# Seven block products in place of eight in an up projection, on input that is normalised first, with the down projection set between them

### What is the reference?

```python
def conv_ffn(h, conv_prev, w_up, conv_w, conv_b, w_down):
    L = h.shape[1]
    up = h @ w_up
    gate, val = up[..., :D_FF], up[..., D_FF:]
    ext = jnp.concatenate([conv_prev.astype(gate.dtype), gate], axis=1)
    acc = conv_b
    for t in range(FFN_CONV):
        acc = acc + ext[:, t:t + L] * conv_w[t]
    y = (jax.nn.silu(acc) * val) @ w_down
    return y, ext[:, ext.shape[1] - (FFN_CONV - 1):]
...
    y, conv_new = conv_ffn(rmsnorm(x, g_ffn), conv_prev, w_up, conv_w, conv_b, w_down)
    return x + y, conv_new
```

### What does the change do?

A unit takes one panel, two blocks of 128 output channels by 1024 rows. With rows and tokens halved too, its 2 x 2 x 2 block products are formed with seven products (Winograd's form of Strassen's method) of 12 matmuls each in place of eight. VectorE makes four sums of weight quarters for each unit (`s1` to `s4`) and combines the products as it reads them from PSUM. Four sums and differences of input quarters (`t1` to `t4`) are made once, ahead of the first unit, from input that has already been multiplied by `rstd`. Activations are kept in groups of 2, 4, 4, 4, 4 and 4 row blocks; from the third unit on, two down products of a group stand inside each unit, and eight follow the last. Down panels take two halves of slot 2, the weight sums slot 3, and the up panels slots 0 and 1. The first two gathers of cached keys are issued near the end of this ConvFFN instead of near its start. The core of the diff:

```diff
-PANELS = 50
-CHUNKS = ((0, 8, 16), (8, 8, 28), (16, 6, 40))
...
+UNITS = NF
+CHUNK_F = (2, 4, 4, 4, 4, 4)
+CHUNK_AT = [sum(CHUNK_F[:g]) for g in range(len(CHUNK_F) + 1)]
+DOWNS = KD * len(CHUNK_F)
+DOWN_FROM = CHUNK_F[0]
+TAIL = 2 * (UNITS - DOWN_FROM)
+def downs_of(u):
+    return (2 * (u - DOWN_FROM), 2 * (u - DOWN_FROM) + 1) if u >= DOWN_FROM else ()
+FFN0 = []
+for _u in range(UNITS):
+    FFN0.append(("U", _u))
+    if downs_of(_u):
+        FFN0.append(("D", downs_of(_u)[0] // 2))
+FFN0 += [("D", _j) for _j in range(TAIL // 2, DOWNS // 2)]
+FF0 = len(FRONT)
+L0 = FF0 + len(FFN0)
...
+def unit_operands(u):
+    d = [("D", j) for j in downs_of(u)]
+    return [("a11", u), ("a12", u)] + d[:1] + [(s, u) for s in ("s1", "s2", "s3", "s4")] + d[1:] + [("a22", u)]
...
+    if F0 <= n < F1:
+        return OPERANDS[n][1][0] in ("s1", "s3") or OPERANDS[n][1] == ("a12", 0)
+    return PANEL_OF[n] < 4 or PANEL_OF[n] > L0 or n in (F0 - 2, F0 - 1)
...
+        b_src = {"b11": h11, "b21": h21, "b22": h22, "t1": by_block(Ef[:, T_AT:T_AT + B4K]), "t2": by_block(Ef[:, T_AT + B4K:T_AT + 2 * B4K]),
+                 "t3": h12, "t4": h21}
...
+            def up_product(n, bank, b):
+                low_ready(pe, n)
+                for k in range(4):
+                    for a, hs in ((0, (b_hi[b], b_lo[b])), (1, (b_hi[b],))):
+                        for x in hs:
+                            last = mm(PS[:, bank, 0:HALF], part(n, a, 512)[:, P * k:P * k + P], x[:, k, :],
+                                      start=(k == 0 and a == 0 and x is hs[0]), stop=(k == 3 and a == 1))
+                done(n, last)
...
+            def down_product(d):
+                n, g = AT["D", d], d // KD
+                nf = CHUNK_F[g]
+                if d >= 2:
+                    pe.wait_ge(down_free, d - 1)
+                else:
+                    for B in BK[4 + 2 * d:6 + 2 * d]:
+                        pe.wait_ge(B.free, B.n)
+                low_ready(pe, n)
+                for k in range(nf):
+                    f = CHUNK_AT[g] + k
+                    if d % KD == 0:
+                        pe.wait_ge(act_ok, f + 1)
+                    for a, hs in ((0, (act_hi(f), act_lo(f))), (1, (act_hi(f),))):
+                        for c, o, w in cuts(FULL):
+                            for x in hs:
+                                last = mm(PS[:, 4 + 2 * (d % 2) + c, 0:w], part(n, a, 512)[:, P * k:P * k + P], x[:, o:o + w],
+                                          start=(k == 0 and a == 0 and x is hs[0]), stop=(k == nf - 1 and a == 1))
+                done(n, last)
...
+            def up_unit(u):
+                d = downs_of(u)
+                if u:
+                    pe.wait_ge(up_a, UA + 2 * u)
+                else:
+                    pe.wait_ge(dense_free[0], ffn_uses("out", 6))
+                    pe.wait_ge(dense_free[2], ffn_uses("out", 7))
+                    pe.wait_ge(hl_ok, HL_BASE[2] + 1)
+                up_product(AT["a11", u], 0, "b11")
+                if u:
+                    pe.wait_ge(up_b, UB + 2 * u)
+                else:
+                    pe.wait_ge(hl_ok, HL_BASE[2] + 2)
+                up_product(AT["a12", u], 1, "b21")
+                if d:
+                    down_product(d[0])
+                if u:
+                    pe.wait_ge(up_d, UD + u)
+                else:
+                    pe.wait_ge(hl_ok, HL_BASE[2] + 3)
+                up_product(AT["s1", u], 3, "t1")
+                pe.wait_ge(up_a, UA + 2 * u + 1)
+                if u == 0:
+                    pe.wait_ge(h2_ok, 3)
+                up_product(AT["s2", u], 0, "t2")
+                if u:
+                    pe.wait_ge(up_c, UC + 3 * u)
+                else:
+                    pe.wait_ge(hl_ok, HL_BASE[2] + 4)
+                up_product(AT["s3", u], 2, "t3")
+                pe.wait_ge(up_b, UB + 2 * u + 1)
+                if u == 0:
+                    pe.wait_ge(h2_ok, 4)
+                up_product(AT["s4", u], 1, "b22")
+                if d:
+                    down_product(d[1])
+                pe.wait_ge(up_c, UC + 3 * u + 2)
+                if u == 0:
+                    pe.wait_ge(hl_ok, HL_BASE[2] + 5)
+                up_product(AT["a22", u], 2, "t4")
...
             def ffn():
-                i = 0
-                for c, (f0, nf, j0) in enumerate(CHUNKS):
-                    for f in range(nf + KD // 2):
-                        for m in range(2):
-                            k = 2 * (f - nf) + m
-                            pe.wait_ge(dense_free[ffn_bank(i)], ffn_uses("ffn", i) - 1)
-                            if k < 0:
-                                given = (lambda k: pe.wait_ge(hl_ok, HL_BASE[3])) if i == 0 else None
-                                fm_piece(4 * (IN0 + j0 + f) + 2 * m, (ffn_bank(i), ffn_bank(i) + 1), (hh, hl), given)
-                            elif k >= 0:
-                                ready = (lambda k: pe.wait_ge(act_ok, f0 + k + 1)) if k == 0 else None
-                                fm_piece(4 * (IN0 + j0 + f) + 2 * m, (ffn_bank(i), ffn_bank(i) + 1), (act_hi, act_lo), ready)
-                            i += 1
+                for u in range(UNITS):
+                    up_unit(u)
+                for d in range(TAIL, DOWNS):
+                    down_product(d)
...
+            def weight_sum(u, i):
+                g = UP["U", u]
+                if i == 1:
+                    dve.wait_ge(*panel_in(g))
+                    if u == 1:
+                        dve.wait_ge(piece_done, F0 // 2)
+                out = lambda j: sum_at(u, j - 1).rearrange("p (k n) -> p k n", n=P)
+                a, b, op = {1: (quarter(g, 2, 1), quarter(g, 2, 2), ALU.add), 2: (out(1), quarter(g, 1, 1), ALU.subtract),
+                            3: (quarter(g, 1, 1), quarter(g, 2, 1), ALU.subtract), 4: (quarter(g, 1, 2), out(2), ALU.subtract)}[i]
+                tt(out(i), a, b, op).then_inc(sum_ok, 1)
+                if i in (1, 3):
+                    dve.wait_ge(sum_ok, 4 * u + i)
...
+                tt(h11, h11, over(0), ALU.mult).then_inc(h_ok, 1)
+                tt(h21, h21, over(0), ALU.mult).then_inc(h_ok, 1)
+                low(F0 - 2)
+                low(F0 - 1)
+                b_low("b11", 1)
+                b_low("b21", 2)
+                low(F0 + 1)
+                dve.wait_ge(h2_ok, 1)
+                tt(b_src["t1"], h12, h11, ALU.subtract).then_inc(h_ok, 1)
+                dve.wait_ge(h_ok, 5)
+                dve.wait_ge(h2_ok, 2)
+                tt(b_src["t2"], h22, b_src["t1"], ALU.subtract).then_inc(h_ok, 1)
+                low(AT["s1", 0])
+                b_low("t1", 3)
+                tt(h12, h22, h12, ALU.subtract).then_inc(h_ok, 1)
+                dve.wait_ge(h_ok, 6)
+                tt(h21, h21, b_src["t2"], ALU.subtract).then_inc(h_ok, 1)
+                low(AT["s3", 0])
+                b_low("t3", 6)
+                b_low("t4", 7)
...
+            def up_unit(u):
+                d = downs_of(u)
+                to = ext if u % 2 == 0 else val
+                at = 2 if u % 2 == 0 else 0
+                one_, two = slice(at, at + HALF), slice(at + HALF, at + TOK)
+                if u % 2 == 0 and u:
+                    act_low(u - 2)
+                    act_low(u - 1)
+                quarter_done(dve, AT["a12", u])
+                dve.wait_ge(up_a, UA + 2 * u + 1)
+                tt(to[0][:, one_], e1, PS[:, 1, 0:HALF], ALU.add).then_inc(up_b, 1)
+                if u:
+                    low(AT["s3", u])
+                if u % 2:
+                    conv_taps(u - 1)
+                if d:
+                    add_down(d[0])
+                if u % 2:
+                    conv_taps(u)
+                quarter_done(dve, AT["s2", u])
+                tt(u2, e1, PS[:, 0, 0:HALF], ALU.add).then_inc(up_a, 1)
+                dve.wait_ge(up_a, UA + 2 * u + 2)
+                tt(u4, u2, PS[:, 3, 0:HALF], ALU.add).then_inc(up_d, 1)
+                if u + 1 < UNITS:
+                    weight_sum(u + 1, 1)
+                    weight_sum(u + 1, 2)
+                quarter_done(dve, AT["s3", u])
+                tt(u3, u2, PS[:, 2, 0:HALF], ALU.add).then_inc(up_c, 1)
+                dve.wait_ge(up_d, UD + u + 1)
+                tt(to[1][:, two], u4, PS[:, 2, 0:HALF], ALU.add).then_inc(up_c, 1)
+                if u + 1 < UNITS:
+                    weight_sum(u + 1, 3)
+                quarter_done(dve, AT["s4", u])
+                tt(to[0][:, two], u4, PS[:, 1, 0:HALF], ALU.add).then_inc(up_b, 1)
+                if u + 1 < UNITS:
+                    dve.wait_ge(sum_ok, 4 * u + 6)
+                    weight_sum(u + 1, 4)
+                if u % 2:
+                    dve.wait_ge(up_b, UB + 2 * u + 2)
+                    gate_times(u - 1)
+                if d:
+                    add_down(d[1])
+                quarter_done(dve, AT["a22", u])
+                dve.wait_ge(up_c, UC + 3 * u + 2)
```

(154 more changed lines are left out.)

215 lines of the change are left out of this document (102 added, 113 removed).

### What did one profiled run look like?

How to read it: one execution, slowest core, us unless ns; L and a number is a source line. 1 busy time by engine, 2 the same in 40 slices (tenths; PEclk the granted TensorE clock), 3 DMA queues, 4 the chain that set the end, 5 groups by cost and what they waited for, 6 DMA issues and landing times.

```text
span 904.3 us, 14843 instructions; the slowest of 8 cores (894.8 to 904.3 us)
## 1 busy us (share of the span) xinstructions
PE 859.8 (95%) x6296; PEld 721.6 (80%) x6296; DVE 404.7 (45%) x672; ACT 316.7 (35%) x567; POOL 314.8 (35%) x262
## 2 busy tenths in 40 slices
PE   4879999998999999999999999999998898999998
PEld 3768877877999999999999999999976776333342
DVE  4845655457453444312444311444743977113330
ACT  4655443274354433322333322334522323111110
POOL 1642222247466444444444444443511012000000
PEclk9999999999999999999999999999997799999999
DMA  9752112123328522222223222222419754999993
GB/s 267 224 145 94 47 48 62 38 77 117 117 94 266 177 90 86 83 82 87 91 93 95 93 94 93 83 70 83 143 49 286 249 194 144 317 312 319 311 330 125
DMA packets 85668, 130.49 MB, mean 144 GB/s; under 512 B 4805, under 2 KB 54119, under 8 KB 83298
## 3 DMA queue, kind: packets, MB, share of 16 engines
q1 hardware_dynamic: 82386, 111.46, 39.1%
q0 software_dynamic: 2672, 17.04, 5.8%
q10 hardware_dynamic: 544, 1.05, 0.4%
HBM read 126.54 MB, written 3.02 MB: 143 GB/s over the span
## 4 chain that ended last, share of the span: by engine, by line
PE 87%; DVE 4%; ACT 2%; issue 2%; POOL 2%; DMA 2%; SPq 0%; ACTq 0%; DVEq 0%; POOLq 0%
PE PS L553 55%; PE PS L592 10%; PE PS L939 8%; PE PS L948 4%; PE PS L577 1%; PE PS L510 1%; POOL prod L2475 1%; PE PS L1118 1%; PE PS L519 1%; PE PS L1063 1%; DMA scr<-mem_t 1%; DMA wring<-w_in_sb 1%; PE PS L683 1%; DVE xT L2238 1%; PE PS L699 1%
## 5 line engine op out<-in xcount | busy, mean ns | idle before, releaser
L2468 POOL TENSOR_TENSOR parts_r<-wring,parts_r 128x512 fp32r<-128x512 f32 (+1 forms) x204 | 272.6, 1338 | 336.9 <-ACT parts_r L1277 336.6
L553 PE MATMUL PS<-hh_r,parts_r 128*128 128x258 f32 x1984 | 374.9, 288 | 6.5 <-DVE parts_r L1764 3.7
L553 PEld LDWEIGHTS PS<-hh_r,parts_r 128*128 128x128 f32 x1984 | 314.3, 192 | 11.0 <-issue 9.2
L553 PE MATMUL PS<-hl_r,parts_r 128*128 128x258 f32 x992 | 263.8, 286 | 0.0
L1277 ACT ACTIVATE parts_r<-wring 128x512 fp32r<-128x512 f32 (+1 forms) x224 | 138.9, 622 | 349.5 <-PE PS L553 300.9
L553 PEld LDWEIGHTS PS<-hl_r,parts_r 128*128 128x128 f32 x992 | 190.3, 192 | 2.1 <-issue 1.9
L553 PE MATMUL PS<-E_r,parts_r 128*128 128x258 f32 x1248 | 152.8, 283 | 0.7 <-DVE E_r L2184 0.7
L553 PEld LDWEIGHTS PS<-E_r,parts_r 128*128 128x128 f32 x1248 | 151.7, 189 | 1.1 <-DVE E_r L2184 0.9
L2118 DVE TENSOR_TENSOR xT<-xT,PS 128x516 f32<-128x516 f32 x32 | 22.2, 692 | 102.2 <-PE PS L553 102.2
L592 PE MATMUL PS<-parts_r,wring_r 128*128 128x512 f32 x192 | 49.4, 419 | 13.8 <-DVE parts_r L1764 11.4
L2207 DVE TENSOR_TENSOR scr<-scr,rstd 128x516 f32<-128x516 f32 x22 | 28.8, 1311 | 75.2 <-ACT scr L1607 75.2
(11 more groups left out here) (411 smaller groups left out, 950.0 us busy)
## 6 DMA issues: line engine op xcount, KB each, us to landing
wring<-w_ffn_up SPq DMA_DIRECT2D x26, 1024.0 KB, 5.4
wring<-w_ffn_down SPq DMA_DIRECT2D x12, 1024.0 KB, 5.6
wring<-w_in_gla SPq DMA_DIRECT2D x8, 1024.0 KB, 5.6
wring<-w_out SPq DMA_DIRECT2D x8, 1024.0 KB, 7.3
wring<-w_in_sb SPq DMA_DIRECT2D x8, 1024.0 KB, 6.1
wring<-w_mem_kv SPq DMA_DIRECT2D x5, 1024.0 KB, 5.2
E<-w_ffn_up SPq DMA_DIRECT2D x5, 1024.0 KB, 16.3
chunk<-w_ffn_up SPq DMA_DIRECT2D x4, 1024.0 KB, 17.0
```

Of the source, the lines that this page charges most:

```text
L553: last = mm(PS[:, banks[c], 0:w], part(n, a, 512)[:, P * k:P * k + P], x(kk)[:, o:o + w] if callable(x) else x[:, kk, o:o + w], start=(q = ...
L2468: gp.tensor_tensor(part_as(n, 1, src, w), src, part_as(n, 0, src, w), ALU.subtract).then_inc(wlo_ok, 1)
```

### What were the times without the change?

| | |
|---|---|
| median of 3 runs | 907.65 us (907.45 to 919.2) |
| profiled execution | 905.99 us; span of its slowest core 904.3 us |
| spans of the 8 cores | 894.8 to 904.3 us |
| granted TensorE clock, by core | 0.979 to 0.987 |
| TensorE busy | 859.8 us (95%) in 6296 matmuls |
| VectorE, ScalarE, GpSimd busy | 404.7, 316.7, 314.8 us (45%, 35%, 35%) |

### What was predicted before the run?

TensorE, busy without a gap inside the ConvFFN, was taken as the limit. 907.7 - 31.7 (fewer matmuls) + 18 (start) + 6 (group borders) + 2 (VectorE holes) = 902; the forecast was 901 us, between 884 and 918.

### Did it help?

The kernel now needs 2.1% more time.

The changed kernel takes 929.28 us (median of 10 runs) against 908.56 us for the kernel before: a ratio of 1.0209, 95% interval 1.0164 to 1.0254. It is slower, and the time lies outside the predicted range; whether it is slower by more than 2% stays open, as the interval reaches to both sides of 1.02. The ratio compares only the runs in which no half of the chip ran at a lower granted clock than the other, and so it is not quite the quotient of the two medians.

What follows compares the result with a forecast made beforehand.

Steps and rivals of the forecast that it cites:

- 264 matmuls fewer at 0.120 us, 31.7 us less: ConvFFN: each of 22 units loses one product of 12 matmuls, all on the path, 31.7 us less.
- The start costs 18 us: 6 before the first product, 12 in the first two units: Input preparation and weight sums queue on VectorE: 6 us before the first product, 12 us of holes in two units.
- Holes at the group borders, 6 us: At four group borders and the last units, down products wait for a late activation: about 1.3 us each, 6 us.
- VectorE has 12 to 14 us of work in a unit of 15.8 us; 2 us of holes: Units of 132 matmuls: VectorE's 12 us of work, 14 with slow operations at 1.33 us, costs 2 us of holes.
- The other side: VectorE sets the pace of every unit, 945 us: Slow sums and fixed-order waits make VectorE the pace: 3 us more in 20 units, about 945 us; chance 0.12.
- The later gathers find idle DMA time: Gathers of cached keys, issued later, should find idle DMA time; no cost was added to the sum.

### Why the prediction missed

The forecast was 901 us, 884 to 918; the kernel takes 929.28 us where the one before takes 908.56 us. The main cause of the slowing: the change puts so much work with two SBUF inputs on VectorE, beside a GpSimd that is busy with the low parts of weights, that VectorE stands still behind GpSimd's instructions and is late for TensorE. With GpSimd's low parts cut to 32 of 512 columns the kernel took 898.3 us, 31.0 us less than the changed kernel, and the weight sums fell from a median of 1.12 us to 0.69 us. The second cause is the preparation of the input ahead of and inside the first unit: narrowed to 32 of 1032 columns it gave 910.1 us, 19.2 us less. Both together gave 882.8 us.

The forecast put 26 us against the saving. Counted in the same terms, TensorE lost 56.1 us in this ConvFFN where the kernel before had lost 3.1 us: 30.2 us at the start, 13.8 us in units 2 to 5, 10.1 us in the full units and 2.0 us in the last down products. Point by point:

- *264 matmuls fewer at 0.120 us, 31.7 us less.* Right. Full units of 132 matmuls without a hole took 15.9 to 16.1 us against 15.84, and with both causes away 25.8 us of it showed in the time.
- *The start costs 18 us: 6 before the first product, 12 in the first two units.* Right in kind, mis-sized: 9.7 before it, 15.4 in unit 0, 5.1 in unit 1, 30.2 us in all. The forecast priced the preparation at 0.69 us per 516 columns, undisturbed. The pieces of 1032 columns took 1.23 us where no GpSimd instruction was ahead of them and up to 3.4 us behind GpSimd's own pieces of the same preparation, which take up to 3.4 us each. It had also left out that the change makes the last two low parts of the stage before on VectorE, behind the multiplies: TensorE waited 7.7 us for them. The wait for the first weight panel, which the forecast named, could not be won back by itself: with the weight sums moved out of its way the multiply began 3.7 to 5.8 us earlier and the kernel took 929.25 us. It is not free either: with the preparation and GpSimd's low parts both narrowed, TensorE still waited 3.4 us for those two low parts, behind weight sums that waited for that panel.
- *Holes at the group borders, 6 us.* Right in place; about 2 us each at units 10 and 14, 3.7 at 18 and 2.0 at the last products, some 9.5 us in all. Unit 6, the first border, lost 0.9 us without any hole. The low part of the activation, which TensorE waits for there, takes 1.19 us in the mean, not 0.69, beside GpSimd; with GpSimd's low parts narrowed it takes 0.70 us and the waits for it fall from 7.3 to 1.4 us. At unit 18 the granted clock was 0.91 as well, against 1.00 at unit 10, and a hole that was 0.3 us longer cost 1.7 us more.
- *VectorE has 12 to 14 us of work in a unit of 15.8 us; 2 us of holes.* This step failed. The work was near the forecast: VectorE was busy 14.9 us in a full unit, and 10.7 us with GpSimd's low parts narrowed. But it was compared with a full unit only. Units 0 and 1 have no down products and the down products of units 2 to 5 have two row blocks, not four, so TensorE needs 10.1 and 13.0 us there. In units 2 and 3 together VectorE was busy 27.8 us and TensorE needs 25.9. Units 2 to 5 lost 13.8 us, against the 2 us forecast for all units, and unit 1 lost 5.1 us (counted with the start above). Two runs bear this out, each on the same loss: with the weight sums of 512 columns cut to 32 the kernel took 912.8 us, 16.5 us less; with GpSimd's low parts cut, units 1 to 5 took 64.8 us in place of 80.9.
- *The other side: VectorE sets the pace of every unit, 945 us.* The mechanism named was the right one, but it held for the short units and the start alone, and was given a chance of 0.12. The 945 us does not follow from its terms: 60 us on top of 907.7 - 31.7 is 936, and with the 18 and 6 us as well 960.
- *The later gathers find idle DMA time.* Not tested alone; the part behind the ConvFFN is 2.6 us longer.

The holes also went with a lower clock. In the kernel before the granted clock was 1.00 from 440 to 560 us. After, it was 0.86 to 0.95 in units 1 to 5, right behind holes of 1 to 4 us, and in unit 2 TensorE was busy 14.7 us with matmuls that need 13.0 us at full clock. Of the 46.4 us lost from unit 0 on, 29.3 us were waits and 17 us such longer matmuls. This part was not taken apart by a run; it went away with the holes (1.00 from unit 1 on with GpSimd's low parts narrowed).

### What carries over to other kernels?

A saving on TensorE that is paid for with elementwise work is priced unit by unit: the shortest unit decides, not the typical one. Before VectorE's work is added up, look at the durations of the same form in the old trace; where a form has two sizes, as 0.69 and 1.33 us here, ask what GpSimd does at that moment, and price with the slow one if GpSimd will be as busy. Where the two engines must both work, splitting GpSimd's instructions frees VectorE only as long as GpSimd has time for it: four instructions of 0.46 us stood in place of one of 1.3 us here, and the kernel took 957.1 us. And when a piece of work is moved to another engine, ask what it will stand behind there, as the two low parts that TensorE waited 7.7 us for.

### What did the runs show of the hardware?

- VectorE beside GpSimd: 512 columns with two SBUF inputs 0.69 us alone, up to 1.75 us beside GpSimd instructions of 1.3 us, up to 1.01 us beside instructions of 0.46 us, up to 2.90 us beside one of 3.40 us. What was added (1.06, 0.32 and 2.21 us) followed the length of GpSimd's instruction and was each time less than it.
- Even an addition of 4 columns (two SBUF inputs) took up to 1.14 us, where the shortest took 0.16 us. The scalar-tensor-tensor form with two SBUF inputs is hit as well: 1.79 us (median) against 0.75 us with GpSimd's low parts narrowed. Additions of 258 columns with one input in PSUM took 0.41 to 0.42 us in the mean with and without them.
- GpSimd's subtraction takes about 1.3 us for 512 columns and 0.46 us for 128.
- A wait of 1.6 us made unit 10 longer by 2.0 us (granted clock 1.00), and one of 1.8 us made unit 18 longer by 3.7 us (granted clock 0.91).
